# An expert loop on one Trainium2 core: the next expert's rows turned behind the up products in place of ahead of them

### What is the reference?

```python
def expert_block(args):
    xb, e = args
    return (jax.nn.silu(xb @ w1[e]) * (xb @ w3[e])) @ w2[e]

out = lax.map(expert_block, (buf.reshape(n_blocks, MOE_BLOCK, D), block_expert)).reshape(-1, D)
y_sorted = out[dest] * gate.reshape(-1)[order][:, None].astype(out.dtype)
```

### Which lines change?

TensorE's queue in the expert loop gets another order: the transposes of the next expert's rows are issued after the up products of the current one and ahead of the down products of the last, where they had been issued first in the turn. The queues of the other engines keep their order.

```diff
             turn_x(0)
             for n in range(NE + 1):
-                if n + 1 < NE:
-                    turn_x(n + 1)
                 if n > 0:
                     turn_g(n - 1)
                 if n < NE:
                     up(n)
+                if n + 1 < NE:
+                    turn_x(n + 1)
                 if n > 0:
                     down(n - 1)
```

### What did one profiled run look like?

The page is one execution under the profiler, slowest core; times in us unless marked ns, Lnnn a source line. Parts: engine busy times, 40 slices in busy tenths (PEclk is TensorE's granted clock), DMA queues, the critical chain, the costliest instruction groups (busy, mean ns, idle before and its releaser), DMA issues. The chain is left out here.

```text
span 1802.3 us, 20271 instructions
## 1 busy us (share of the span) xinstructions
PE 1619.7 (90%) x7889; PEld 1312.4 (73%) x7889; DVE 1025.1 (57%) x1003; ACT 879.2 (49%) x1028; POOL 394.1 (22%) x266
## 2 busy tenths in 40 slices
PE   6999989999989999697999897399999999999990
PEld 5788767777878788465788686388887877777770
DVE  5100154444454465475632533788888888888872
ACT  5311154444444322364421322278777777777762
POOL 2222143232221432155332000101111111111110
PEclk8999989999999999798999898599999999999995
DMA  5222111112122110562331433589999999999965
GB/s 154 82 94 74 45 25 41 42 36 65 54 53 66 53 52 24 152 188 84 120 122 64 163 106 145 213 322 382 376 373 370 366 354 370 354 356 361 354 229 207
DMA packets 165659, 319.46 MB, mean 177 GB/s; under 512 B 28080, under 2 KB 105008, under 8 KB 156352
## 3 DMA queue, kind: packets, MB, share of 16 engines
q1 hardware_dynamic: 154624, 295.13, 46.7%
q0 software_dynamic: 9216, 16.81, 3.7%
q10 hardware_dynamic: 1728, 6.29, 1.0%
HBM read 292.90 MB, written 42.04 MB: 186 GB/s over the span
## 5 line engine op out<-in xcount | busy, mean ns | idle before, releaser
L2406 DVE TENSOR_TENSOR weights_lo<-weights_raw,weights_hi 128x2048 fp32r<-128x2048 f32 x192 | 437.3, 2291 | 87.2 <-ACT weights_hi L2347 87.0
L2347 ACT ACTIVATE weights_hi<-weights_raw 128x2048 fp32r<-128x2048 f32 x192 | 366.1, 1918 | 115.9 <-DMA weights_raw<-in_w 67.7
L250 PE MATMUL ps<-h_hi,w_hi 128*128 128x512 f32 x768 | 310.1, 404 | 4.8 <-ACT gate_stage L1027 3.2
L250 PE MATMUL ps<-h_lo,w_hi 128*128 128x512 f32 x768 | 304.5, 396 | 0.0
L250 PE MATMUL ps<-h_hi,w_lo 128*128 128x512 f32 x768 | 304.3, 396 | 0.0
L445 POOL TENSOR_TENSOR w_lo<-w_raw,w_hi 128x1024 fp32r<-128x1024 f32 x48 | 118.1, 2460 | 390.5 <-ACT w_hi L441 389.9
L250 PEld LDWEIGHTS ps<-h_hi,w_hi 128*128 128x128 f32 x768 | 145.3, 189 | 37.7 <-issue 5.7
L2324 POOL DMA_INDIRECT sum_rows<-y_out,gather_src x32 | 61.9, 1933 | 497.8 <-ACT y_out L2360 497.8
L250 PEld LDWEIGHTS ps<-h_hi,w_lo 128*128 128x128 f32 x768 | 144.7, 188 | 35.3
L250 PEld LDWEIGHTS ps<-h_lo,w_hi 128*128 128x128 f32 x768 | 145.1, 189 | 31.3
L2477 PE MATMUL ps<-weights_hi,x_hi 128*128 128x512 f32 x512 | 161.4, 396 | 0.0
(11 more groups left out here) (321 smaller groups left out, 2660.1 us busy)
## 6 DMA issues: line engine op xcount, KB each, us to landing
weights_raw<-in_w SPq DMA_DIRECT2D x256, 512.0 KB, 6.7
weights_raw<-in_w SPq DMA_DIRECT2D x64, 1024.0 KB, 12.9
w_raw<-in_w_in SPq DMA_DIRECT2D x48, 512.0 KB, 4.0
row_sums<-a_rows SPq DMA_DIRECT2D x8, 1024.0 KB, 6.8
gate<-gate_rows SPq DMA_DIRECT2D x16, 512.0 KB, 4.3
gate_rows<-gate_stage SPq DMA_DIRECT2D x28, 256.0 KB, 4.6
x_all<-in_x SPq DMA_DIRECT2D x8, 512.0 KB, 7.2
silu_z<-stage ACTq DMA_DIRECT2D x8, 512.0 KB, 2.6
```

Of the source, the lines that this page charges most:

```text
L250: ins = pe.matmul(out[n], a, b[n], start=opens, stop=closes)
L2347: act.activation(weights.hi[:, s, :, :], weights.raw[:, r, :, :], ACT.Copy).then_inc(w_hi_done[s], 1)
L2406: dve.tensor_tensor(weights.lo[:, s, :, :], weights.raw[:, r, :, :], weights.hi[:, s, :, :].bitcast(F32), ALU.subtract).then_inc(w_lo_done ...
```

### How long did it take before?

| What | Value |
|---|---|
| time, median of 3 runs | 1808.87 us (1807.65 to 1810.59) |
| profiled execution, its own time | 1804.09 us |
| span of the profiled execution | 1802.3 us |
| granted TensorE clock, mean | 0.955 |
| TensorE matmul busy | 1619.7 us, 90% |
| VectorE busy | 1025.1 us, 57% |
| ScalarE busy | 879.2 us, 49% |
| GpSimd busy | 394.1 us, 22% |
| VectorE weight splits (weights_lo) | 192, 2291 ns each |
| ScalarE weight splits (weights_hi) | 192, 1918 ns each |

### What was expected?

TensorE was taken to pace the expert stage at 18.6 us an expert; the late turn's chain makes it 22.9. Thirty experts add 129 us, the first iteration some 8: 1808.9 + 137 = 1946 us, 8 in 10 between 1922 and 1975.

### Did it help?

The edit cost 9.2% of the run time.

The kernel after the change takes 1976.08 us (median of 4 runs, 1972.89 to 1976.20) against 1808.26 us (median of 4 runs) before: a ratio of 1.0922, 95% interval 1.0903 to 1.0941. It is slower by 168 us. The forecast of 1946 us had the direction and the mechanism; the median lies 1 us above the upper end of its range, 1975 us.

The account below looks back on a forecast made before the run.

Parts of the forecast that it names:

- The main cause: Expert stage, ScalarE and VectorE queues: x_out waits until the w1 and w3 products are over, and the splits behind it wait too.
- The loop: Expert stage, one expert: chain from turn through copy, splits, multiply, turn_g and products takes 22.9 us, 4.3 above 18.6; thirty: +129 us.
- The first multiply: First iteration of the expert stage: no down product hides the chain, some 8 us more by estimate.
- The clock: TensorE in the new gaps: a lower clock could lift the time; no size given.
- the second down wave's stall: TensorE's down products, about 5.5 us with this stall inside, fit under the 10.3 us before turn_g and add nothing.
- The bound on the other side: Expert stage: if ScalarE and VectorE caught up within down's time, only the gather's wait goes, about 1789 us; chance of faster 0.02.

### Why was the prediction right in its direction and mechanism, and short by 30 us?

**The main cause was foretold and is shown.** ScalarE and VectorE work through fixed queues in which the copy of the next expert's turned rows stands ahead of three weight splits, the silu and the multiply. With the turn behind the up products, that copy waits for them to end (212.8 us of ScalarE in 500), and all that stands behind it waits too. With TensorE's new order kept and only these copies moved to the end of the two queues, the kernel took 1810.2 us against 1976.1 (1808.3 before): the whole loss of 168 us comes from what stands behind the late copies, some 30 us of it by way of the clock, and none is the late turn in itself. With less to load as well, the loops with the late turn are 17.85 us long, against 17.80 in the fastest before. The Trainium skill says of ScalarE and VectorE that they are strictly first in, first out (TensorE: Matmul & The Clock Gate, section "Architectural detail: the array is 16× 32×32, not 1× 128×128"). The trace agrees: ScalarE was idle for 10.67 us ahead of the copy, while in 500 us no split waited for its transfer.

**The loop was sized right, for full clock.** I had summed 22.9 us for it from the durations before, along the chain from the turned rows over the copy, three splits and the multiply to the turning of the activations (turn_g), the up products and the next turn. Eleven of the thirty loops are 22.88 or 22.89 us long, and with TensorE's waits filled by matmuls that nothing reads all full loops are, to 0.02 us, the first excepted. The thirty loops before took 18.48 us on average, so at full clock the thirty had to grow by 132 us, where I had said 129. The first multiply came 7.5 us later, where I had said some 8.

**The clock was named and given no price; this is the step that failed.** I wrote that a lower TensorE clock in the new gaps could lift the time, and put nothing for it in the sum. In 19 of 30 loops the clock fell to half (granted 0.51, the 1.2 GHz level) at the head of the up products, after TensorE's waits of 2.48 us for a split of the second down wave and of 1.95 to 1.99 us for the multiply (in the first of them after one of 10.24 us), and in the loop looked at closely stayed there for 3.44 us. Each of these loops took 24.33 to 24.52 us; the surplus is 19 x 1.56 = 29.6 us. It is nearly all of what the forecast of 1946 lacked. With the waits filled, the granted clock was 1.00 and the kernel 22 us faster, 1954.1 us, for more work. The same page of the Trainium skill gives the clock gate two levels, 1.2 and 2.4 GHz (section "What's actually happening"). The trace agrees, with stretches of 0.50, 0.51 and 1.00.

**That the second down wave's stall adds nothing held at full clock, though its size was off.** I had put the down products, with TensorE's stall for the split of their second wave inside, at about 5.5 us, to fit under the 10.3 us before turn_g. They took 8.5 us (1510.81 to 1519.3) of 10.5, and still fitted. Moving the silu and the multiply ahead of the splits made this stall longer, 2.96 in place of 2.48 us, and the loop at full clock shorter, 21.11 in place of 22.88.

**The bound on the other side was too low, and the reading behind it was wrong.** I took TensorE for the pacemaker of the whole stage before and put the kernel at about 1789 us if only the gather's wait went. With that wait gone (the copies moved to the end of the queues) the kernel took 1810.2 us, as before. In place of the gather's 16.8 us in 500, TensorE waited 13.8 us in stalls of at most 1.0 us, and ScalarE's waits for raw weights were 108.2 us, up from 67.7. With only 5.24 MB loaded for an expert in place of 6.29, the same kernel took 1785.7. Before the change TensorE was busy almost throughout in the early loops (17.80 us at the shortest); from the twelfth to the last but one they are 18.2 to 19.4 us long with two exceptions. ScalarE's waits for raw weights grow there too, from 11.8 us between 1200 and 1400 us to 49.9 between 1400 and 1700. That transfers set the later loops before the change as well, and the wait for the gather was only where TensorE felt it, is my reading; no run took load off that kernel itself.

### What carries over to other kernels?

Moving an operation in one engine's queue delays everything that stands behind its consumers in theirs: before a producer is issued later, list what stands after the first wait for it on every other engine, and move those waits along with it. The new loop can be summed from the old durations, as the chain from the late producer through the queues and back; here it gave 22.9 us, a quarter of a microsecond of it estimated, and 22.88 was measured. Then ask for every new wait of the matmul engine where the clock would fall, and whether a second wait stands behind it to hide that. A wait for a transfer that goes by reordering is a gain only where the transfers have room: look at the loops in which they set the pace.

### What did the runs show that I had not expected?

Work that nothing reads made the kernel faster. In the kernel with the silu and the multiply directly behind the copies, twelve matmuls for each expert, 384 in all, took 78 us off (1970.5 to 1892.3), since without them the clock was at half (granted 0.50) for 6 us after one wait of 2.96 us in each of 26 loops. The cost of the clock depends on where it falls: during the down products, with a wait still to come, the loop stayed at 22.88 us; at the head of the up products it grew by 1.56 us; and with no second wait in the loop it cost 23.9 - 21.1 = 2.8 us in each of those 26. A schedule with less waiting in sum can so be hardly faster. With the silu and the multiply moved ahead of the splits, TensorE's wait for the multiply, up to 1.99 us a loop, was gone, and its two waits together fell from 83.7 us in 500 to 62.2; the kernel gained only 6 us (1976.1 to 1970.5).
